# Sample's value products of both layers with the weights stationary in four column tiles, then copied, folded and turned

**Profile.** How to read it: one execution, slowest core, us unless ns; L and a number is a source line. 1 busy time by engine, 2 the same in 40 slices (tenths; PEclk the granted TensorE clock), 3 DMA queues, 4 the chain that set the end, 5 groups by cost and what they waited for, 6 DMA issues and landing times.

```text
span 732.1 us, 14414 instructions
## 1 busy us (share of the span) xinstructions
PE 702.9 (96%) x5105; PEld 593.7 (81%) x5105; DVE 430.2 (59%) x1064; ACT 331.7 (45%) x888; POOL 124.5 (17%) x191
## 2 busy tenths in 40 slices
PE   6899999999999999999999999999899999999996
PEld 4888888888888888677889779998687787876784
DVE  5647676767666666843443653218775776765524
ACT  7453535353535353422563533324554453544422
POOL 3311010101011102010102210224221222210012
PEclk9999999999999999999999999999999999999998
DMA  8550505050505040009244421202300303013303
GB/s 248 138 148 6 148 4 151 2 154 0 151 1 152 3 152 2 1 25 292 95 150 165 146 88 56 74 27 77 102 1 1 102 1 116 1 36 99 133 2 122
DMA packets 69630, 61.74 MB, mean 84 GB/s; under 512 B 7529, under 2 KB 56193, under 8 KB 69569
## 3 DMA queue, kind: packets, MB, share of 16 engines
q1 hardware_dynamic: 69568, 60.94, 26.9%
HBM read 50.88 MB, written 10.04 MB: 83 GB/s over the span
## 4 chain that ended last, share of the span: by engine, by line
PE 83%; DVE 7%; ACT 3%; DMA 2%; SPq 2%; issue 1%; POOL 1%; POOLq 0%; DVEq 0%; ACTq 0%
PE bank L550 16%; PE bank L552 15%; PE bank L551 15%; PE bank L866 3%; PE bank L856 3%; PE bank L890 3%; PE bank L1263 2%; PE bank L1280 2%; PE bank L1231 2%; PE bank L1282 2%; PE bank L1281 2%; PE bank L768 2%; PE bank L833 1%; PE bank L1211 1%; PE bank L900 1%
## 5 line engine op out<-in xcount | busy, mean ns | idle before, releaser
L550 PE MATMUL bank<-whi,hthi 128*128 128x384 f32 (+3 forms) x376 | 130.8, 348 | 2.0 <-DVE wlo L2094 1.2
L551 PE MATMUL bank<-wlo,hthi 128*128 128x384 f32 (+3 forms) x376 | 125.8, 335 | 0.0
L552 PE MATMUL bank<-whi,htlo 128*128 128x384 f32 (+3 forms) x376 | 125.7, 334 | 0.0
L550 PEld LDWEIGHTS bank<-whi,hthi 128*128 128x128 f32 x376 | 70.9, 189 | 7.8 <-issue 5.9
L2094 DVE SCALAR_TENSOR_TENSOR wlo<-raw,g_col,whi 128x512 fp32r<-128x512 f32 (+2 forms) x104 | 68.7, 709 | 12.7 <-ACT whi L1406 12.7
L550 PE MATMUL bank<-hthi,whi 128*128 128x256 f32 (+1 forms) x256 | 74.4, 290 | 0.0
L1937 POOL TENSOR_TENSOR rstd<-msq,neg_half 128x4 f32<-128x4 f32 x32 | 36.6, 1142 | 218.5 <-DVE msq L2144 218.5
L552 PE MATMUL bank<-hthi,wlo 128*128 128x256 f32 (+1 forms) x256 | 72.7, 284 | 0.0
L551 PE MATMUL bank<-htlo,whi 128*128 128x256 f32 (+1 forms) x256 | 72.7, 284 | 0.0
L551 PEld LDWEIGHTS bank<-wlo,hthi 128*128 128x128 f32 x376 | 71.1, 189 | 1.5
L552 PEld LDWEIGHTS bank<-whi,htlo 128*128 128x128 f32 x376 | 70.9, 189 | 1.7
(11 more groups left out here) (269 smaller groups left out, 1492.6 us busy)
## 6 DMA issues: line engine op xcount, KB each, us to landing
raw<-in_w_in_a SPq DMA_DIRECT2D x64, 256.0 KB, 3.8
raw<-in_w_in_b SPq DMA_DIRECT2D x24, 256.0 KB, 3.6
raw<-in_w_o_a SPq DMA_DIRECT2D x16, 256.0 KB, 3.5
raw<-in_w_kv_b SPq DMA_DIRECT2D x16, 256.0 KB, 5.3
raw<-in_w_o_b SPq DMA_DIRECT2D x16, 256.0 KB, 4.2
raw<-in_w_q_b SPq DMA_DIRECT2D x16, 192.0 KB, 4.0
x_in<-in_x_prompt SPq DMA_DIRECT2D x4, 512.0 KB, 5.0
out<-qkn SPq DMA_DIRECT2D x8, 256.0 KB, 2.4
```

The costliest lines, as they stand in the source:

```text
L550: eng.matmul(dst, st[0], mv[0], start=(k == 0), stop=False)
L551: eng.matmul(dst, st[0], mv[1], start=False, stop=False)
L552: mm = eng.matmul(dst, st[1], mv[0], start=False, stop=(k == n - 1))
```

**Starting point.**

| what | before |
| --- | --- |
| median of 3 runs (lowest to highest) | 735.86 us (734.9 to 737.71) |
| the profiled execution: time, span | 733.91 us, 732.1 us |
| TensorE matmul (PE) busy | 702.9 us, 96% |
| TensorE weight load (PEld) busy | 593.7 us, 81% |
| VectorE (DVE) busy | 430.2 us, 59% |
| ScalarE (ACT) busy | 331.7 us, 45% |
| chain that ended last, by engine | PE 83%; DVE 7%; ACT 3%; DMA 2% |
| granted TensorE clock | 0.997 of full speed |
| matmul, first layer's sample values, lines 878 and 879 | 32 records each, 233 and 228 ns |
| matmul, second layer's sample values, lines 1258 and 1259 | 16 records each, 282 and 286 ns |
| matmul, second layer's sample scores, lines 1224 and 1226 | 16 records each, 309 and 308 ns |

**Reference program.**

```python
SEQ = 512; DEC_SEQ = 32; PAST_LEN = 128; SB_HEAD_DIM = 64; MLA_NOPE = 128; MLA_ROPE = 64; MLA_V = 128
def sb_attend(q, k, v, t0):
    z = einsum('bqhd,bkhd->bhqk', q, k) * (SB_HEAD_DIM ** -0.5)
    ...
    w = where(mask, exp(log_sigmoid(z) + after), 0.0)
    return einsum('bhqk,bkhd->bqhd', w, v)               # sample's value product, layer 1
def mla_attend(q, k_nope, k_pe, v, t0):
    s = (einsum('bqhd,bkhd->bhqk', q[..., :MLA_NOPE], k_nope)
         + einsum('bqhr,bkr->bhqk', q[..., MLA_NOPE:], k_pe)) * (MLA_QK ** -0.5)   # scores, layer 2
    ...
    return einsum('bhqk,bkhd->bqhd', softmax(where(mask, s, NEG_BIG)), v)          # value product, layer 2
```

**Change tried.** In both layers the sample's value product is written the other way round: the 32 columns of weights are stationary and the values move. The four matmuls of a step go to four column tiles of 32 columns, each closed by itself, with no addition in PSUM. VectorE copies the four parts to SBUF (parts_a, parts_d, letters F and A), and TensorE then adds each head's two parts and turns them in one go, by matmuls that hold the copy stationary and move columns of the identity (fold_a: four matmuls, fold_d: two). The gate reads the folded columns. In the first layer the fold stands behind chunk C3 on TensorE and the gate behind C3 on VectorE; in the second the fold stands behind the third turn. The scores of the sample in the second layer are issued as both heads' first products, then both heads' second products.

```diff
-PE_A = [..., ("T", 1), ("O", 0), ("C", 3), ("T", 2), ...]
+PE_A = [..., ("T", 1), ("O", 0), ("C", 3), ("F", 0), ("T", 2), ...]
-DVE_A = [..., ("D", 0), ("O", 0), ("C", 2), ("W", 0), ("D", 1), ("C", 3), ("N", 2), ...]
+DVE_A = [..., ("D", 0), ("F", 0), ("C", 2), ("W", 0), ("D", 1), ("C", 3), ("O", 0), ("N", 2), ...]
-PE_D = [..., ("O", 0), ("S", 3), ("T", 2), turn(2), chunk(4), ...]
+PE_D = [..., ("O", 0), ("S", 3), ("T", 2), turn(2), ("A", 0), chunk(4), ...]
-DVE_D = [..., chunk(3), ("O", 0), ("S", 3), ("N", 3), ("R", 3), chunk(4), ...]
+DVE_D = [..., chunk(3), ("A", 0), ("S", 3), ("N", 3), ("R", 3), ("O", 0), chunk(4), ...]
...
 out_a, o == 0:
                     for h in range(2):
-                        pe.matmul(OUT[r, 0:SMP], vc[:, par, r], wts[:, 0, c], start=True, stop=False)
-                        mm = pe.matmul(OUT[r, 0:SMP], smpn[2 * SMP:3 * SMP, par, r], wts[2 * SMP:3 * SMP, 1, c],
-                                       start=False, stop=True)
-                    mm.then_inc(s_av, 1)
+                        pe.matmul(OUT[2 * h * SMP:(2 * h + 1) * SMP, 0:HD], wts[:, 0, c], vc[:, par, r],
+                                  start=True, stop=True, skip_group_check=True)
+                        mm = pe.matmul(OUT[(2 * h + 1) * SMP:(2 * h + 2) * SMP, 0:HD], wts[own, 1, c], smpn[own, par, r],
+                                       start=True, stop=True, skip_group_check=True)
+                    mm.then_inc(s_av_parts, 1)
...
+            def fold_a(p, par):
+                pe.wait_ge(s_av_copy, p + 1)
+                for j in range(2):
+                    for h in range(2):
+                        r = slice(h * HD, (h + 1) * HD)
+                        mm = pe.matmul(OUT[r, HD:HD + SMP], wts[:, 0, :], ident[:, (2 * h + j) * SMP:(2 * h + j + 1) * SMP],
+                                       start=(j == 0), stop=(j == 1), skip_group_check=True)
+                mm.then_inc(s_av, 1)
...
 score_d, u == 0:
                     for h in range(2):
-                        pe.matmul(b[o, 0:SKEY], q2n[:, par, h, SEQ:TOK], k2t[:, par, h, SEQ:KEYS], start=True, stop=False)
-                        mm = pe.matmul(b[o, 0:SKEY], q2s[r, par, :], kpet[r, :], start=False, stop=True)
+                        pe.matmul(b[h * SMP:(h + 1) * SMP, 0:SKEY], q2n[:, par, h, SEQ:TOK], k2t[:, par, h, SEQ:KEYS],
+                                  start=True, stop=False, skip_group_check=True)
+                    for h in range(2):
+                        mm = pe.matmul(b[h * SMP:(h + 1) * SMP, 0:SKEY], q2s[r, par, :], kpet[r, :],
+                                       start=False, stop=True, skip_group_check=True)
...
 out_d, o == 0:
-                        pe.matmul(OUT[:, c], v2[0:SMP, par, h, NT, :], wts2[0:SMP, 0, c], start=True, stop=False)
-                        mm = pe.matmul(OUT[:, c], v2[:, par, h, TT, :], wts2[:, 1, c], start=False, stop=True)
+                        pe.matmul(OUT[2 * h * SMP:(2 * h + 1) * SMP, 0:VD], wts2[0:SMP, 0, c], v2[0:SMP, par, h, NT, :],
+                                  start=True, stop=True, skip_group_check=True)
+                        mm = pe.matmul(OUT[(2 * h + 1) * SMP:(2 * h + 2) * SMP, 0:VD], wts2[:, 1, c], v2[:, par, h, TT, :],
+                                       start=True, stop=True, skip_group_check=True)
...
+            def fold_d(p):
+                pe.wait_ge(s_av2_copy, p + 1)
+                for j in range(2):
+                    mm = pe.matmul(OUT[:, VD:VD + 2 * SMP], parts2[:, :],
+                                   ident[:, :].rearrange("p (h j c) -> p h j c", h=2, j=2)[:, :, j, :],
+                                   start=(j == 0), stop=(j == 1))
...
+            def parts_a(p):
+                dve.wait_ge(s_av_parts, p + 1)
+                v.tensor_scalar(wts[:, 0, :], OUT[:, 0:HD], 1.0, None, ALU.mult).then_inc(s_av_copy, 1)
...
+            def parts_d(p):
+                dve.wait_ge(s_av2_parts, p + 1)
+                v.tensor_scalar(parts2[:, :], OUT[:, 0:VD], 1.0, None, ALU.mult).then_inc(s_av2_copy, 1)
```

More of the change, by code:

```diff
@@ L83 @@
 PE_A = [("C", 0), ("S", 0), ("C", 1), ("D", 0), ("X", 0), ("C", 2), ("X", 1), ("T", 0), ("D", 1), ("T", 1), ("O", 0),
-        ("C", 3), ("T", 2), ("M", 0), ("D", 2), ("O", 1), ("T", 3), ("X", 2), ("T", 4), ("D", 3), ("X", 3), ("G", 0),
+        ("C", 3), ("F", 0), ("T", 2), ("M", 0), ("D", 2), ("O", 1), ("T", 3), ("X", 2), ("T", 4), ("D", 3), ("X", 3), ("G", 0),
         ("X", 4), ("T", 5), ("T", 6), ("O", 2), ("Z", 0), ("T", 7), ("T", 8), ("O", 3), ("G", 1), ("O", 4)]
@@ L88 @@
          ("G", 0), ("X", 4), ("T", 5), ("T", 6), ("T", 7), ("T", 8), ("W", 3), ("G", 1), ("Z", 0), ("H", 0)]
-DVE_A = [("C", 0), ("N", 0), ("C", 1), ("S", 0), ("N", 1), ("D", 0), ("O", 0), ("C", 2), ("W", 0), ("D", 1), ("C", 3),
-         ("N", 2), ("M", 0), ("N", 3), ("O", 1), ("D", 2), ("D", 3), ("O", 2), ("G", 0), ("O", 3), ("E", 0), ("W", 1), ("V", 0),
+DVE_A = [("C", 0), ("N", 0), ("C", 1), ("S", 0), ("N", 1), ("D", 0), ("F", 0), ("C", 2), ("W", 0), ("D", 1), ("C", 3),
+         ("O", 0), ("N", 2), ("M", 0), ("N", 3), ("O", 1), ("D", 2), ("D", 3), ("O", 2), ("G", 0), ("O", 3), ("E", 0), ("W", 1), ("V", 0),
          ("W", 2), ("W", 3), ("G", 1), ("O", 4), ("H", 0)]
@@ L98 @@
            ("N", 3), ("W", 2), ("M", 0), ("X", 2), ("G", 0), ("X", 3), ("W", 3), ("V", 0), ("X", 4), ("G", 1), ("Z", 0), ("E", 0)]
-PE_Z = [("S", 0), ("D", 0), ("R", 0), ("D", 1), ("T", 0), ("R", 1), ("T", 1), ("O", 0), ("R", 2), ("T", 2), ("D", 2),
+PE_Z = [("S", 0), ("D", 0), ("R", 0), ("D", 1), ("T", 0), ("R", 1), ("T", 1), ("O", 0), ("R", 2), ("T", 2), ("D", 2), ("F", 0),
         ("R", 3), ("O", 1), ("T", 3), ("R", 4), ("T", 4), ("D", 3), ("R", 5), ("O", 2), ("T", 5), ("R", 6), ("T", 6),
@@ L104 @@
          ("T", 6), ("T", 7), ("T", 8), ("H", 0), ("W", 0), ("W", 1)]
-DVE_Z = [("S", 0), ("D", 0), ("D", 1), ("O", 0), ("D", 2), ("O", 1), ("D", 3), ("O", 2), ("O", 3), ("O", 4), ("H", 0),
+DVE_Z = [("S", 0), ("D", 0), ("D", 1), ("F", 0), ("O", 0), ("D", 2), ("O", 1), ("D", 3), ("O", 2), ("O", 3), ("O", 4), ("H", 0),
          ("W", 0), ("W", 1)]
@@ L128 @@
 PE_D = [chunk(0), ("P", TT), chunk(1), ("S", 0), ("S", 1), turn(0), chunk(2), ("T", 0), ("S", 2),
-        ("T", 1), turn(1), chunk(3), ("O", 0), ("S", 3), ("T", 2), turn(2), chunk(4), ("S", 4), ("T", 3),
+        ("T", 1), turn(1), chunk(3), ("O", 0), ("S", 3), ("T", 2), turn(2), ("A", 0), chunk(4), ("S", 4), ("T", 3),
         chunk(5), turn(3), ("T", 4), ("S", 5), ("O", 1), turn(4), chunk(6), ("S", 6), ("T", 5), turn(5), chunk(7), ("S", 7),
@@ L137 @@
 DVE_D = [chunk(0), ("N", 0), ("S", 0), chunk(1), ("R", 0), ("S", 1), ("N", 1), ("R", 1), chunk(2), ("S", 2), ("N", 2),
-         ("W", 0), ("R", 2), chunk(3), ("O", 0), ("S", 3), ("N", 3), ("R", 3), chunk(4), ("S", 4), ("N", 4), ("R", 4),
+         ("W", 0), ("R", 2), chunk(3), ("A", 0), ("S", 3), ("N", 3), ("R", 3), ("O", 0), chunk(4), ("S", 4), ("N", 4), ("R", 4),
          ("W", 1), chunk(5), ("S", 5), ("N", 5), ("R", 5), ("O", 1), ("W", 2), chunk(6), ("S", 6), ("N", 6), ("R", 6),
@@ L163 @@
           ("F", 5), ("T", 8), ("W", 0), ("E", 6), ("F", 6), ("O", 2)]
+LAST_V = [w if w != ("O", 0) else ("A", 0) for w in LAST_D]
+LAST_V.insert(LAST_V.index(("H", 3)), ("O", 0))
+LAST_D.insert(LAST_D.index(("H", 3)), ("A", 0))
 MX = sum(w == "X" for w, _ in PE_A[:PE_A.index(("M", 0))])
@@ L175, with order_d @@
 AHEAD = {"C", "M", "G", "X", "Z", "Q", "K", "Y", "N", "B", "V"}
-def order_d(p, step):
-    return FILL_D if p < 0 else step if p + 1 < MP else LAST_D
+def order_d(p, step, last=LAST_D):
+    return FILL_D if p < 0 else step if p + 1 < MP else last
 def rope_tables():
@@ L262, in build @@
         wts2 = alias("wts2", [P, 2, 2 * SMP], o_pe - 4 * ROPE)[0]
+        parts2 = alias("parts2", [P, VD], o_pe - 4 * ROPE)[0]
         ssq = keep("ssq", [P, 2, 4])
@@ L391, in build @@
         s_av = sem("s_av")
+        s_av_parts = sem("s_av_parts")
+        s_av_copy = sem("s_av_copy")
         s_glo = sem("s_glo")
@@ L464, in build @@
         s_av2 = sem("s_av2")
+        s_av2_parts = sem("s_av2_parts")
+        s_av2_copy = sem("s_av2_copy")
         s_zeros_e = sem("s_zeros_e")
@@ L874, in out_a @@
                     pe.wait_ge(s_vcd[par], 8 * (p - par) + 16)
+                    own = slice(2 * SMP, 3 * SMP)
                     for h in range(2):
-                        r = slice(h * HD, (h + 1) * HD)
-                        c = slice(h * SMP, (h + 1) * SMP)
-                        pe.matmul(OUT[r, 0:SMP], vc[:, par, r], wts[:, 0, c], start=True, stop=False)
-                        mm = pe.matmul(OUT[r, 0:SMP], smpn[2 * SMP:3 * SMP, par, r], wts[2 * SMP:3 * SMP, 1, c],
-                                       start=False, stop=True)
-                    mm.then_inc(s_av, 1)
+                        r, c = slice(h * HD, (h + 1) * HD), slice(h * SMP, (h + 1) * SMP)
+                        pe.matmul(OUT[2 * h * SMP:(2 * h + 1) * SMP, 0:HD], wts[:, 0, c], vc[:, par, r],
```

(32 more changed lines are left out.)

**Outcome.** Slower: a run takes 0.77% more time than it did.

The changed kernel takes 742.09 us (median of 6 runs, 740.16 to 743.74) against 736.1 us of the kernel before beside it (6 runs): the ratio is 1.0077, 95% interval 1.0061 to 1.0094. It is slower by about 5.7 us.

What follows compares the result with a forecast made beforehand. TensorE, busy for 96% of the span, was taken to bound the kernel. First layer's fold +4.8 us, scores -2.4 us, second layer's products and fold +1.0 us: +3.4 us, 739.3 us, 8 times in 10 between 734.6 and 742.3 us.

Steps and rivals of the forecast that it cites:

- No overlap of the column tiles: First layer's four sample products: heights still alternate, so each waits for its predecessor; about 0.95 us a step, as before.
- The strongest way to the other side: Both layers' products: column tiles overlap despite different heights, about 4.5 us sooner, 731.4 us; chance of over 0.5% faster 0.13.
- First layer's fold: TensorE, first layer: eight added records and two shape changes cost 0.6 us a step, +4.8 us over eight steps.
- Scores grouped by shape: Second layer's sample scores: two shape changes instead of four, about 0.95 us instead of 1.55; -2.4 us over four steps.
- Second layer's products and fold: Second layer: value products go from 1.25 to about 1.2 us, the fold adds 0.3 us; +1.0 us over four steps.
- The added VectorE copies find slack: VectorE: the 12 added copies of some 0.2 us fit into its slack; no time was added for them.

**Why the prediction was right, and the steps that were off.**

The kernel became slower, as forecast, by 5.7 us instead of 3.4 us; 742.09 us lies just inside the range of 734.6 to 742.3 us, by 0.2 us, while the kernel's own runs spread from 740.16 to 743.74 us.

**The main cause.** TensorE was busy for 96% of the span and got a fold per step, the matmuls that add and turn the parts: 0.50 us in each of the first layer's 8 steps and 0.45 us in each of the second's 4, 5.8 us in the trace. With waits for VectorE removed, leaving out the folds took the kernel from 738.76 to 733.69 us, 5.1 us. The second cause is those waits, TensorE's for VectorE in the last steps of a layer: taking them out took 742.09 us to 738.76 us, 3.3 us by the medians and 2.6 us by the ratios to the kernel before. Against both stood 3.0 us won by the new order of the scores. What was to pay for the first layer's fold did not come: the products in four column tiles took 0.90 us a step against 0.92 us before, because each matmul has another tile height than its predecessor.

**No overlap of the column tiles: right.** The forecast read from the kernel before that a matmul of another tile height waits for its predecessor, even in other columns, and expected 0.95 us a step. Shown by the same matmuls in another order: with the two heads' products of one height next to each other, a pair took 0.23 us instead of 0.45 us, and the kernel 735.97 us, level with before. The strongest way to the other side, an overlap in spite of the different heights, thus did not occur. The Trainium skill, TensorEngine Tiling (Array Packing), section Tiling Modes, lists 128×32 and 32×32 as different modes and says: "Changing tiling mode (not just tile) drains the TensorE". This case's traces agree: 0.23 us from one height to the next, two matmuls of one height in that same time.

**First layer's fold: right, a little too high.** Forecast 0.6 us a step, 4.8 us; measured 0.50 us, 4.0 us.

**Scores grouped by shape: right, a little too low.** Forecast -2.4 us; 0.79 us instead of 1.55 us a step make -3.0 us in the trace, and the kernel before with this order alone was 2.6 us faster. Two matmuls of one shape took no more than one, so each group cost 0.39 us, not the 0.48 us assumed.

**Second layer's products and fold: the term was too small.** Forecast +1.0 us; the fold moved the rest by 0.45 us a step instead of 0.3 us, and the products took 1.34 us instead of the assumed 1.2 us, because the last of them now differs in width from the score matmul behind it. That makes 2.1 us. With the wait behind it the term measured 2.9 us: 735.95 us with the first layer put back as before, less 733.08 us of the kernel before with the scores' order alone, two kernels that differ in this term only.

**"The added VectorE copies find slack": wrong.** VectorE has slack on average, 59% busy, but its list is fixed, and in three places TensorE waited for a copy or a gate that stood behind other work: 1.2, 1.1 and 0.6 us, all in the last steps of a layer, where the projections of a next step no longer lie between. Moving three entries of VectorE's list, and nothing on TensorE, brought the 738.76 us above; a wait for a weight tile (wlo) was also 0.6 us shorter in that kernel's trace, and that it was for the same reason is not shown. The forecast named no place where the copies and the gate would find their slack, and put their cost at nothing.

These waits are what lies between 3.4 and 5.7 us. The terms that the forecast did name come to +3.0 us in the trace instead of +3.4: the first layer 0.9 us less than forecast, the scores 0.6 us less, the second layer's products and fold 1.1 us more. That these errors nearly cancel is luck, and it is luck too that the waits left the time inside the range.

Undone in the first layer alone, the change came to 735.95 us: the first layer is the loss, and in the second the scores' gain pays for the fold.

**What to carry to other kernels.**

In these runs column tiles ran at once only between matmuls of one tile shape, so before splitting work over them, sort the queue by shape. Where a sort is all that is needed, as in the scores here (0.76 us a step for two swapped lines), it is the whole gain: the kernel before with that sort alone, at 733.08 us, is the fastest here that computes everything. A product that must be turned or added afterwards on the engine that already limits the kernel pays for most of that (5.1 us of the 6.1 us of TensorE's busy time that the folds took), so weigh the fold against what the split saves in the trace, and not against the number of columns. Where a result goes through another engine and back, look for the steps at the ends of a loop in which the work between hand-over and return is missing; an average busy share does not show them. The sorted products together with VectorE's better order, and the swap in the second layer with sorted products alone, were not run.

**What the runs showed of the hardware that was not expected.**

Two small fp32 matmuls in different column tiles cost as much as one when their tiles have one shape: 0.40 us for a pair of 128 rows by 32 columns with 160 columns moving, and 0.39 us for one. A change of width costs as much as one of height: 0.34 us from a 128\*32 product to the 128\*128 matmul behind it, and 0.33 us from 32\*32 to 128\*32, where a 128\*128 product was followed by another 128\*128 after 0.24 us.

For 3.4 us the granted clock of TensorE was at its lower level, 1.2 GHz, in the changed kernel's profiled execution. These are two stretches around it, with TensorE's busy time first, and PEclk as the mean of the stretch.

```profile
522.00:526.00 4.00, 1.55 (x10) 0.94 (x8) 2.75 (x7) 3.44 (x8) 1.15 (x2) 0.95 0.01 2
526.20:529.20 3.00, 3.00 (x54) 2.73 (x56) 0.83 (x3) 0.38 (x1) 0.00 (x0) 0.54 0.00 0
```

Ahead of it TensorE had been busy for 1.55 of 4 us, the gap between the layers. The kernel before has the same gap, also 1.55 of 4 us, and kept the clock of 1.00 behind it in its profiled execution; there the sample's projection took 1.9 us, here 3.2 us. Such a stretch was seen in the profiles of several of the kernels, in one of them at another place, and the mean granted clock of the kernel before itself varies between 0.994 and 0.998 over its runs. What decides whether the clock falls was not tried. It does not explain the loss: at one and the same mean clock of 0.996, four executions of the changed kernel have a median of 742.2 us, and eleven of the kernel before, taken beside the experiments, one of 736.3 us.
